# Storing the FFN's weights as bf16 one pass earlier: even slabs in pass 0, odd slabs in pass 1

### What does this kernel compute?

```python
# x: [4096, 1024] on each core; mem: [256, 1024]
h = rms_norm(x);  u, q, k, v = split(h @ w_in)
attn = moba_attention(rope(rms(q)), rope(rms(k)), v)      # 8 heads of 64, own block and the best 3 earlier ones
pool = causal_window_means(u, windows=(2, 4, 8, 16)) @ pool_w * pool_scale
x = x + concat(pool, attn) @ w_out
x = x + cross_attention(rms_norm(x), rms_norm(mem))       # 4 heads of 256, w_xq, w_xkv, w_xo
h = rms_norm(x)
up = causal_conv3(h @ w_up) + conv_b                      # w_up: 1024 x 5632
gate, val = split(up)                                     # 2816 each
x = x + (silu(gate) * val) @ w_down                       # w_down: 2816 x 1024
```

### What does the change do?

`later` marks an FFN load that is not stored though its slab is not kept yet. `key` is (kind, pass, slab). Before, a load counted as later in pass 0 for even slabs and in passes 0 and 1 for odd ones; now it does only for odd slabs in pass 0. Even slabs are thus stored in pass 0 and come from `kept_d` from pass 1 on; odd ones are stored in pass 1 and come from `kept_d` from pass 2 on. There are 38 casting loads of FFN slabs fewer (19 in pass 1, 19 in pass 2), 38 plain ones more, and as many stores as before. The queue that issues a load follows from the same flag.

```diff
-        later = key[0] in ("up", "down") and key[1] < 1 + key[2] % 2
+        later = key[0] in ("up", "down") and key[1] == 0 and key[2] % 2 == 1
         if what and not again and not later:
             place = kept[what] = len(kept)
             stores[s] += 1
```

### What did one profiled run look like?

How to read it: one execution, slowest core, us unless ns; L and a number is a source line. 1 busy time by engine, 2 the same in 40 slices (tenths; PEclk the granted TensorE clock), 3 DMA queues, 4 the chain that set the end, 5 groups by cost and what they waited for, 6 DMA issues and landing times.

```text
span 2391.7 us, 45573 instructions; the slowest of 8 cores (2370.4 to 2391.7 us)
## 1 busy us (share of the span) xinstructions
PE 2140.2 (89%) x14006; PEld 1050.9 (44%) x14006; DVE 1384.6 (58%) x2346; ACT 1405.9 (59%) x2318; POOL 626.8 (26%) x757
## 2 busy tenths in 40 slices
PE   5779779997799989999899999999999999998888
PEld 2434335443344434444454444544445444553333
DVE  4455873668626784358824587255772456712484
ACT  4445443654536656467674687656878468883451
POOL 2222560127301371113601055010450102400031
PEclk9879999999999999999999999999999999999999
DMA  9968858478773765635446343563434633334234
GB/s 192 192 175 176 144 100 200 137 155 179 157 211 107 195 176 149 198 96 171 121 140 178 124 142 108 147 185 111 135 105 138 187 102 109 109 103 150 77 127 132
DMA packets 133720, 349.31 MB, mean 146 GB/s; under 512 B 15472, under 2 KB 22384, under 8 KB 133104
## 3 DMA queue, kind: packets, MB, share of 16 engines
q1 hardware_dynamic: 114560, 287.77, 39.2%
q0 software_dynamic: 18928, 58.63, 15.7%
HBM read 354.50 MB, written 48.76 MB: 169 GB/s over the span
## 4 chain that ended last, share of the span: by engine, by line
PE 50%; DVE 14%; issue 13%; POOL 9%; ACT 6%; DMA 5%; SPq 1%; DVEq 0%; POOLq 0%; ACTq 0%
PE dd L767 16%; PE dd L1150 11%; PE dd L1085 6%; POOL SCR L747 5%; PE dd L910 5%; DVE SCR L1660 4%; DVE SCR L1663 3%; PE dd L1106 3%; PE dd L962 3%; DMA kept_d<-WR 2%; DVE HT L1482 2%; ACT PT L1383 1%; POOL SCR L744 1%; POOL SCR L686 1%; POOL SCR L637 1%
## 5 line engine op out<-in xcount | busy, mean ns | idle before, releaser
L767 PE MATMUL dd<-HT,WR 128*128 128x512 bf16 x3216 | 757.0, 383 | 75.0 <-DVE SCR L1663 62.6
L767 PEld LDWEIGHTS dd<-HT,WR 128*128 128x128 bf16 x3216 | 300.8, 99 | 445.3 <-issue 138.1
L1383 ACT ACTIVATE PT<-dd 128x1024 bf16<-128x1024 f32 (+2 forms) x387 | 366.2, 961 | 127.3 <-PE dd L1085 84.8
L1150 PE MATMUL dd<-SCR,WR 128*128 128x512 bf16 x1320 | 321.2, 382 | 6.1 <-DVE SCR L1663 3.8
L1397 ACT ACTIVATE SCR<-dd,VEC 128x512 f32<-128x512 f32 x352 | 273.2, 777 | 68.1 <-PE dd L767 64.3
L1660 DVE SCALAR_TENSOR_TENSOR SCR<-dd,VEC,SCR 128x511 f32<-128x511 f32 x352 | 261.6, 743 | 79.4 <-ACT ZZ L1398 78.0
L1085 PE MATMUL dd<-QTA,KR 80*128 80x512 bf16 x896 | 271.3, 385 | 18.9 <-ACT SCR L1383 7.5
L1663 DVE SCALAR_TENSOR_TENSOR SCR<-dd,VEC,SCR 128x510 f32<-128x510 f32 x352 | 263.4, 748 | 38.2 <-DVE SCR L1660 1.8
L1219 ACT ACTIVATE SCR<-XT 128x512 bf16<-128x512 f32 x128 | 80.8, 631 | 286.1 <-DVE XT L1489 275.9
L637 POOL TENSOR_TENSOR SCR<-SCR 128x512 f32<-128x512 f32 x64 | 83.3, 1301 | 615.7 <-DVE SCR L1503 615.6
L1368 ACT ACTIVATE SCR<-SCR 128x512 f32<-128x512 f32 x176 | 111.7, 635 | 211.2 <-POOL SCR L744 210.4
(11 more groups left out here) (159 smaller groups left out, 2779.7 us busy)
## 6 DMA issues: line engine op xcount, KB each, us to landing
WR<-kept_d SPq DMA_DIRECT2D x207, 512.0 KB, 4.2
WR<-kept_d SPq DMA_DIRECT2D x88, 352.0 KB, 3.5
XS<-xT SPq DMA_DIRECT2D x112, 256.0 KB, 4.4
WR<-w_up POOLq DMA_DIRECT2D x39, 512.0 KB, 7.7
WR<-kept_d SPq DMA_DIRECT2D x73, 256.0 KB, 3.3
XT<-xT SPq DMA_DIRECT2D x64, 256.0 KB, 5.3
yT<-OST SPq DMA_DIRECT2D x64, 256.0 KB, 5.2
kept_d<-WR SPq DMA_DIRECT2D x25, 512.0 KB, 7.0
```

The costliest lines, as they stand in the source:

```text
L767: mm = pe.matmul(PSB[bank][:, 0:cols], wt[:, k, cc * 128:(cc + 1) * 128], src[:, k, 0:cols], start=(k == 0), stop=(k == KC - 1))
L1150: mm = pe.matmul(PSB[bank], wt[:, k % 11, :], ACTT[:, k, :], start=(k == 0), stop=(k == NC - 1))
L1383: act.activation(PT3[m % 3][:, 0:end], DD[m % 2][:, 0:end], AF.Exp, scale=0.125).then_inc(a_pt, 1)
```

### What were the times without the change?

| | |
|---|---|
| median of 3 runs | 2388.9 us (2386.35 to 2398.2) |
| the profiled execution | 2392.74 us, span 2391.7 us |
| spans of the 8 cores | 2370.4 to 2391.7 us |
| mean granted TensorE clock, by core | 0.969 to 0.976 |
| PE busy | 2140.2 us (89%) |
| DVE, ACT, POOL busy | 1384.6 (58%), 1405.9 (59%), 626.8 us (26%) |
| DMA moved | 349.31 MB; HBM read 354.50 MB, written 48.76 MB |
| share of 16 DMA engines: q1 (plain), q0 (casting) | 39.2%, 15.7% |

### What was expected?

The VectorE, GpSimd, VectorE chain of a gate/value pair, not bytes, was taken to set the up projections' pace in passes 0 and 1. 6.6 + 3.3 + 1 - 2 = 8.9 us gained, to 2380 us, range 2366 to 2393.

### Faster or slower?

Run time stayed within half a per cent, down by 0.42%.

The kernel after the change takes 2382.82 us against 2391.45 us, medians of 20 runs each; the ratio of the compared runs is 0.9958, 95% interval 0.9945 to 0.997. That is 8.6 us by the medians and 10 us by the ratio. The profiled execution took 2388.84 us, with a span of 2386.6 us on its slowest core. Runs in which the cores of one die had a lower clock (three of the change's 20, 2490.99 to 2625.24 us, without which its median is 2381.98 us; also one of the two with three stores moved, 2470.31 us) are outside the ratios, the mean spans and the medians of the experiments.

A forecast was written before the change was run, and what follows sets the result against it.

The forecast's parts named there:

- The pace of the up stage: FFN up projections, passes 0 and 1: set by the VectorE, GpSimd, VectorE chain of a gate/value pair, not by bytes.
- 11 up casts of 0.6 us in pass 1, 6.6 us: Pass 1's up projection: 11 casting loads fewer, each issue on GpSimd lengthening VectorE's L1701 by about 0.6 us; gain 6.6 us.
- Half of that in pass 2, 3.3 us: Pass 2's up projection: 11 casts fewer, counted at half since TensorE is busy 86 of 100 us; gain 3.3 us.
- The casts of the down slabs lie where TensorE is full, and give nothing: FFN down slabs: removing their casting loads gains nothing, because TensorE is full there.
- 1 us for the waits on keys: The one 3.4 us wait on keys may shrink by 1 us as DMA eases in passes 1 and 2.
- 2 us for pass 0's stores: Pass 0 gets 19 stores; longer landings charged at 2 us, as pass 1 before carried 22 casts and 11 stores.
- The way to the other side: Pass 0: queue and casts fall behind the stores, TensorE waits 2 us in each of 11 stored slabs; about 2402 us.

### Why was the prediction right in its total, and where its steps missed?

**The outcome and its cause.** The change gains 8.6 us (2391.45 to 2382.82, ratio 0.9958, interval 0.9945 to 0.997); 8.9 us and a time of about 2380 us were forecast. The main cause is that GpSimd no longer issues 38 of the FFN's 76 weight loads of passes 1 and 2; most of what this saves is in the up stages. With those 38 loads kept at half their bytes but issued from GpSimd's stream again, pass 1's up stage took 120.3 us, against 115.8 with the change and 120.4 before, and the stages of passes 1 and 2 together gave back 7.4 us, 5.9 of them in the up stages; the mean core then ended 2.4 us earlier than before the change, and not 9.8. The rest is two effects of opposite sign: in that same run the lighter traffic still saved 8.5 us in passes 1 and 2, 7.2 of them in the down stages, and pass 0, with its 19 stores, took 5.0 us longer (4.9 with the change itself).

**The pace of the up stage: right.** The prediction said that VectorE and GpSimd set it there, not bytes. The run with halved bytes and GpSimd's issue kept shows just that for pass 1, where the stage took 120.3 us against 120.4 before.

**11 up casts of 0.6 us in pass 1, 6.6 us: right in kind, too large.** The stage fell by 4.6 us, also when only the up slabs were changed (120.4 to 115.8). The size of one, 2.05 to 1.43 us, was read rightly; the count was not. An issue lengthens VectorE's product only where a GpSimd operation on SBUF follows it while the product runs. In the first ten gate/value pairs the schedule puts one, a square, behind every second pair only. Seven products of the pass had an issue taken from in front of a square; beside an issue with nothing behind it the product takes 0.69 us. 7 x 0.61 is 4.3 us, and over the eight cores the products' sum fell by 4.2 us (29.6 to 25.4).

**Half of that in pass 2, 3.3 us: the stage gained 2.6, only in part for that reason.** With the loads issued by GpSimd again the stage gave back 1.4 of the 2.6 us. With the up slabs alone pass 2's up stage gained 0.4 us (115.9 to 115.5), with the down slabs alone 1.9, so it was not the 11 up casts that the prediction counted. Pass 2's casts of odd slabs had stood mostly at the pairs without a square: the first ten products were 0.69 and 1.43 us in turn already before the change. The prediction had read the cost of an issue from two products of that pass, 1.44 and 2.08 us, and the longer was one of only three such; the operation behind its issue was another one, L686, that takes as long as the square.

**"The casts of the down slabs lie where TensorE is full, and give nothing", with 1 us for the waits on keys: wrong, the largest miss.** Pass 1's down stage fell from 65.2 to 59.7 us and pass 2's from 66.4 to 63.2, and with only the down slabs changed by 5.9 and 3.2 us. TensorE was busy 59.9 of 65.2 us in pass 1's; it waited 4.9 us on average for the attention keys to be loaded (1.4 after), and ran the same work 2.0 us faster at a clock of 0.99 against 0.95. Those 3.5 and 2.0 us are the stage's 5.5. One wait of 3.4 us on one core had been valued at 1 us. In pass 2's, TensorE's busy time fell from 65.1 to 62.8 us.

**2 us for pass 0's stores, since pass 1 had carried as many casts and stores before: too small, and its place was missed.** Pass 0 lost 4.9 us, 0.5 in up and 4.4 in down. The model held for the up stage, the only one whose rows were compared. In the down stage loads of XS, slices of the layer's input, landed after 17.6 us in place of 6.9 on the worst core, VectorE stood for them up to 11.3 us, and TensorE behind it. Over the cores of all the kernels profiled, the stage took 56.6 to 58.3 us where this wait was 1.2 us or less and 58.7 to 69.0 us where it was 3.4 us or more. With the down slabs' stores alone the stage rose by 2.9 us, with the up slabs' alone by 1.1. With three of the eight down stores moved out of pass 0 it took 58.2 us, against 60.5 in the change's execution beside it, a difference within the scatter of the cores.

**Why the total came out.** Forecast were 9.9 us in the up stages, 1 for keys and -2 for pass 0. Measured were 7.2 us in the up stages of passes 1 and 2, 8.7 in their down stages, and -4.9 in pass 0. The terms missed by -2.7, +7.7 and -2.9 us, and about 1 us was lost elsewhere. That the total came out is luck. The way to the other side, TensorE waiting for weight slabs behind pass 0's stores, did not come, as it waited for none in that pass: the cost came through another load, that of XS.

What stays open is why the clock in pass 1's down stage rises; it goes with fewer waits in that stage, but no run held the waits and changed the clock, or the reverse. Open too are what made TensorE's busy time shorter in pass 2's down stage at nearly the same clock, why the same stores delay XS on some cores and not on others (and not on the same ones in the next execution), and whether it is the stores near the XS loads that do it or all of them.

### What carries over to other kernels?

In this kernel a load's issue in GpSimd's stream cost VectorE time only through the GpSimd operation on SBUF that followed it: look at each pair in the timeline, with the parity of the schedule, before multiplying a cost by a count. A DMA change must be priced in each stage for every transfer that shares the queues, above all the small loads that an in-order engine stands for (XS, keys), and not for the moved slabs alone. A stage in which TensorE is 92% busy can still have waits worth several microseconds (4.9 here), and cutting a kernel's stages by events on all cores shows terms that a total hides when they cancel.

### What did the runs show of the hardware that was not expected?

- The issue of a load on GpSimd (0.59 us) did not lengthen a VectorE product with two SBUF inputs that ran beside it: 0.69 us. GpSimd's multiply of 1.05 us did: 1.43 us, or 2.05 us with the issue ahead of the multiply. It was the same for a bf16 load and for a casting one.
- With 19 stores more in pass 0, the landing of a 256 KB load went from a median of 6.9 to 17.6 us on one core and stayed at 7.6 us on another in the same execution. The stage's time then spread from 56.6 to 69.0 us over the cores, where it had been 56.6 to 58.2.
